# Four joins of a two-block transformer kernel in another order: weight splits, decays, experts' end, one-hot products

## What was changed

Feed-forwards: ScalarE casts weight parts 4 and 5 ahead of the root of the norm, not behind the first silu. Decays: the row's logits are transposed a column later, behind that column's second product, and what follows moves by a column too. Experts: the four products with ones of a step run in one piece behind the hidden rows' transpose, no longer one after each input chunk, over four banks in place of two; there is one more weight slot, lent separately, and two gather buffers, not three. At the experts' end the last pair's rows are copied and split half by half, partly straight from the bank; the first three weight parts of the feed-forward are split behind that; and `first3` runs the first tile's passes bank by bank, waiting for one weight half at a time.

```diff
+def first3(k, W, parts, banks, ws, xh, xl, r0, r1):
+    cols = list(enumerate(split(r0, r1)))
+    k.P.wait_ge(*parts.high.at(1))
+    for i, b in enumerate(banks):
+        k.P.wait_ge(*W.cast.at(i + 1))
+        for j, (c0, c1) in cols:
+            k.mm(k.ps[:, b + j, 0:c1 - c0], ws[i][0][0], xh[0][:, c0:c1], True, False)
+    k.P.wait_ge(*parts.low.at(1))
+    for i, b in enumerate(banks):
+        for j, (c0, c1) in cols:
+            k.mm(k.ps[:, b + j, 0:c1 - c0], ws[i][0][0], xl[0][:, c0:c1], False, False)
+    for i, b in enumerate(banks):
+        k.P.wait_ge(*W.rest.at(i + 1))
+        for j, (c0, c1) in cols:
+            k.mm(k.ps[:, b + j, 0:c1 - c0], ws[i][1][0], xh[0][:, c0:c1], False, False)
...
@@ class Experts
-        k.lend(*(x[:, 0:more - EARLY, :] for x in k.both("rmore", [128, more, SLOT], st)), *free)
+        both = k.both("rmore", [128, more, SLOT], st)
+        k.lend(*(x[:, 0:1, :] for x in both), route.rturn.at(4))
+        k.lend(*(x[:, 1:more - EARLY, :] for x in both), *free)
...
-        return {"x": (0, 0), "in": (2, 3), "h": (4, 4), "out": (6, 7), "to": (1, 5)}[what][e % 2]
+        if what == "to":
+            return (1, 3, 5, 7)[e % 4]
+        if what == "in" and e == 1:
+            return 3
+        return {"x": 0, "in": 2, "h": 4, "out": 6}[what]
...
             if e:
                 self.turn_pe(e - 1)
-                for n in self.steps(e)[3:]:
+                for n in self.steps(e):
                     self.to_pe(n)
...
-            if beside and c:
-                self.to_pe(beside[c - 1])
...
@@ Experts.act
             if e == NE:
-                for i in range(3):
-                    self.ahead.cast_act(i)
+                self.ahead.cast_act(0)
...
-                if p:
+                if e > NE - 2:
+                    A.wait_ge(*self.y_act.at(e))
+                    A.copy(self.yh[q % 2][p:p + 64, 0:512], self.yb[q % 2][p:p + 64, 0:512]).then_inc(self.high.next(), 1)
+                elif p:
...
+        self.ahead.cast_act(1)
+        self.ahead.cast_act(2)
...
@@ Experts.dve
+            if e == NE - 1:
+                V.tensor_scalar(self.to[:, 1, :], self.route.row, pair[:, NE // 2 - 1:NE // 2], None, ALU.is_equal).then_inc(
+                    self.ones.next(), 1)
...
             if e == NE:
-                for i in range(3):
-                    self.ahead.rest_dve(i)
-            if e:
+                self.first_rest_dve()
+                self.second_rest_dve()
+            elif e:
...
+    def second_rest_dve(self):
+        k, V = self.k, self.k.V
+        y, yh, yl = (x[1][64:128] for x in (self.yb, self.yh, self.yl))
+        out = k.ps[64:128, self.bank("out", NE - 1), :]
+        V.wait_ge(*self.outof.at(2 * NE))
+        V.tensor_copy(yh[:, 512:1024], out).then_inc(self.split.next(), 1)
+        V.wait_ge(*self.split.last())
+        V.tensor_tensor(yl[:, 512:1024], out, yh[:, 512:1024].bitcast(F32), SUB).then_inc(self.y_dve.next(), 1)
+        V.wait_ge(*self.high.at(NE // 2 + 1))
+        V.tensor_tensor(yl[:, 0:512], y[:, 0:512], yh[:, 0:512].bitcast(F32), SUB).then_inc(self.low.next(), 1)
...
@@ BlockEnd.dve
+        add(0)
         V.wait_ge(*self.mhigh.at(1))
...
-        add(0)
         add(1)
-        for m in range(6):
+        self.low_dve(0)
+        for i in range(3):
+            W.rest_dve(i)
+        add(2)
+        for m in range(1, 6):
...
@@ BlockEnd.pe, between_pe
-        for m in range(6):
+        for m in range(3):
             exp.to_pe(4 * NE - 8 + m)
...
-        if t in (1, 2):
-            self.exp.to_pe(4 * NE - 3 + t)
+        if 0 < t < 6:
+            self.exp.to_pe(4 * NE - 6 + t)
...
@@ Ffn.first_pe, Ffn.act
-                ws = [self.W.halves_pe(i) for i in range(3)]
-            ins = beside3(k, norm.parts, banks, ws, uh, ul, self.r0, L, t)
+                ws = [self.W.columns(i) for i in range(3)]
+                first3(k, self.W, norm.parts, banks, ws, uh, ul, self.r0, L)
+            else:
+                ins = beside3(k, norm.parts, banks, ws, uh, ul, self.r0, L, t)
...
+        W.ahead_act(0, 5)
         self.norm.root_act()
...
@@ Decays, ConvFourier.pe (act1, act2, dve1, dve2 move likewise)
+    def logits_pe(self):
+        k, P = self.k, self.k.P
         self.bank["logit"] = b = k.pair()
         P.wait_ge(*self.row_out.at(1))
...
+                if j == 1 and x == 0:
+                    dec.logits_pe()
...
-            if j == 1:
+            if j == 2:
                 dec.pe2()
```

More of the change, by code:

```diff
@@ L569, in halves_pe, with columns @@
         self.k.P.wait_ge(*self.rest.at(i + 1))
+        return self.columns(i)
+    def columns(self, i):
         n = self.size[i] // 128
@@ L1553, in __init__ @@
         sb("rpad", [128, (mix.oh_at - k.nc.sbuf_base) // 4])
-        self.raw, self.xg = mix.oh, sb("xg", [128, 3, D])
-        sb("rpad2", [128, D])
+        self.raw, self.xg = mix.oh, sb("xg", [128, 2, D])
         self.sent = k.uT.rearrange("p a c -> p (a c)")[:, 0:4 * D].rearrange("p (i d) -> p i d", i=4)
@@ L1833, in __init__ @@
         sig = k.sig
-        self.got = [sig.pdma(f"got{i}") for i in range(3)]
+        self.got = [sig.pdma(f"got{i}") for i in range(2)]
         self.xturn, self.hturn, self.into, self.outof = sig.pe("xturn"), sig.pe("hturn"), sig.pe("into"), sig.pe("outof")
@@ L1838, in __init__ @@
         self.prod, self.h_out, self.y_dve, self.low = sig.dve("eprod"), sig.dve("ehout"), sig.dve("ey"), sig.dve("eylow")
-        self.ones, self.added = sig.dve("eones"), sig.dve("eadded")
+        self.ones, self.added, self.split = sig.dve("eones"), sig.dve("eadded"), sig.dve("esplit")
         self.sigs = [self.added, self.outof, self.silu]
@@ L1855, in bank @@
             return 6 + e % 2
-        return {"x": (0, 0), "in": (2, 3), "h": (4, 4), "out": (6, 7), "to": (1, 5)}[what][e % 2]
+        if what == "to" and e >= 4 * NE - 8:
+            return 6 + e % 2
+        if what == "to":
[3 more added lines that the diff above has]
+        return {"x": 0, "in": 2, "h": 4, "out": 6}[what]
     def steps(self, e):
@@ L1882, in pe @@
                 self.product_pe("in", e, self.xT[:, e % 2], self.chunk_in(e), 4, self.x_out.at(e + 1), self.into,
-                                self.steps(e), self.prod.at(e + 1))
+                                self.prod.at(e + 1))
                 if e == 0:
                     self.nxt.meta_pe()
-            else:
-                for n in self.steps(e)[0:3]:
-                    self.to_pe(n)
             if e + 1 < NE:
@@ L1892, in pe @@
                 self.turn_pe(e - 1)
-                for n in self.steps(e)[3:]:
+                for n in self.steps(e):
                     self.to_pe(n)
                 self.product_pe("out", e - 1, self.hT[:, (e - 1) % 2], self.chunk_out(e - 1), 2, self.h_out.at(e),
-                                self.outof, (), self.y_act.at(e), self.y_dve.at(e))
+                                self.outof, self.y_act.at(e), self.y_dve.at(e))
     def to_pe(self, n):
@@ L1901, in to_pe @@
         if m == 0:
-            k.P.wait_ge(*self.low.at(q + 1))
+            k.P.wait_ge(*self.low.at(q + 2 if q == NE // 2 - 1 else q + 1))
             k.P.wait_ge(*self.ones.at(q + 1))
@@ L1912, in rows_pe, with product_pe @@
         q, p = e // 2, slice(64 * (e % 2), 64 * (e % 2) + 64)
-        k.P.wait_ge(*self.got[q % 3].at(16 * (q // 3 + 1)))
+        k.P.wait_ge(*self.got[q % 2].at(16 * (q // 2 + 1)))
         for x in range(8):
-            ins = k.P.transpose(k.ps[:, b, 64 * x:64 * x + 64], self.xg[p, q % 3, 128 * x:128 * x + 128], k.ident[p, p])
+            ins = k.P.transpose(k.ps[:, b, 64 * x:64 * x + 64], self.xg[p, q % 2, 128 * x:128 * x + 128], k.ident[p, p])
         ins.then_inc(self.xturn.next(), 1)
         k.give((b,), self.x_out.at(e + 1))
-    def product_pe(self, what, e, x, chunk, n, ready, used, beside, *free):
+    def product_pe(self, what, e, x, chunk, n, ready, used, *free):
         k, b = self.k, self.bank(what, e)
@@ L1987, in dve @@
         for e in range(NE + 1):
-            for n in self.steps(e)[0:3]:
-                self.add_dve(n)
             if e:
@@ L2016, in dve, with first_rest_dve @@
                         self.low.next(), 1)
+    def first_rest_dve(self):
+        k, V = self.k, self.k.V
+        y, yh, yl = (x[1][0:64] for x in (self.yb, self.yh, self.yl))
+        V.wait_ge(*self.y_dve.at(NE - 1))
+        V.tensor_copy(yh[:, 512:1024], y[:, 512:1024]).then_inc(self.split.next(), 1)
+        V.wait_ge(*self.split.last())
+        V.wait_ge(*self.high.at(NE // 2))
+        V.tensor_tensor(yl, y, yh.bitcast(F32), SUB).then_inc(self.low.next(), 1)
+    def second_rest_dve(self):
+        k, V = self.k, self.k.V
+        y, yh, yl = (x[1][64:128] for x in (self.yb, self.yh, self.yl))
+        out = k.ps[64:128, self.bank("out", NE - 1), :]
+        V.wait_ge(*self.outof.at(2 * NE))
+        V.tensor_copy(yh[:, 512:1024], out).then_inc(self.split.next(), 1)
```

(21 more changed lines are left out.)

## What the kernel has to compute

```python
def hierarchical_moe(v2d, ...):            # first block, 32 experts, top 2 of one group
    xb = v_pad[tok_b]                      # the rows of one expert
    a, u = jnp.split(xb @ w_e_in[e], 2, axis=-1)
    ys = (jax.nn.silu(a) * u) @ w_e_out[e] # times the gate, added to the token's row
...
def second_block(x, ...):
    h = h + 0.5 * rmsnorm(swiglu(rmsnorm(h, n[0]), ffn1_wi, ffn1_wo), n[1])
    h = h + rmsnorm(hybrid_mixer(rmsnorm(h, n[2]), ...), n[3])   # Fourier, short conv, delta net
    h = h + 0.5 * rmsnorm(swiglu(rmsnorm(h, n[4]), ffn2_wi, ffn2_wo), n[5])
...
    beta = sigmoid(b_logit)                # the delta net's decays, from 16 columns of w_in
    g = -exp(A_log) * softplus(a_logit + dt_bias)
```

## The kernel as it stood

| what | value |
|---|---|
| median of 3 runs (lowest to highest) | 2758.57 us (2757.43 to 2765.26) |
| the profiled execution's own time, and its span | 2761.96 us, 2760.6 us |
| TensorE (PE) busy | 2623.9 us, 95% |
| VectorE (DVE) busy | 1295.7 us, 47% |
| ScalarE (ACT) busy | 888.7 us, 32% |
| DMA moved | 381.57 MB, mean 138 GB/s |
| DMA in each 40 us stretch of 760 to 1200 us (experts) | 413 to 421 GB/s |
| PE busy in a 40 us stretch of the same time | 37.47 to 39.89 us |
| mean granted clock, share of full speed | 0.979 |

### Its profile

How to read it: one execution, slowest core, us unless ns; L and a number is a source line. 1 busy time by engine, 2 the same in 40 slices (tenths; PEclk the granted TensorE clock), 3 DMA queues, 4 the chain that set the end, 5 groups by cost and what they waited for, 6 DMA issues and landing times. The chain is left out here.

```text
span 2760.6 us, 37859 instructions
## 1 busy us (share of the span) xinstructions
PE 2623.9 (95%) x15898; PEld 2039.4 (74%) x15898; DVE 1295.7 (47%) x2274; ACT 888.7 (32%) x1319; POOL 149.6 (5%) x201
## 2 busy tenths in 40 slices
PE   8999999999899999999999999899999999799997
PEld 6778788767543333349999989788879776588885
DVE  4446566534433333355343465454544434643444
ACT  4334445333221111133222242445444322421322
POOL 0000000000100000000000000031230400000000
PEclk9999999999899999999999999999999999899998
DMA  4012121144599999963222222211111122222321
GB/s 142 16 63 70 54 61 58 51 144 138 204 416 420 420 420 420 421 256 119 88 92 92 78 82 70 94 58 51 58 58 46 63 92 93 86 98 92 99 86 59
DMA packets 78200, 381.57 MB, mean 138 GB/s; under 512 B 9944, under 2 KB 10200, under 8 KB 52816
## 3 DMA queue, kind: packets, MB, share of 16 engines
q1 hardware_dynamic: 71856, 357.14, 35.1%
q0 software_dynamic: 5456, 20.11, 1.9%
q10 hardware_dynamic: 720, 1.90, 0.2%
HBM read 372.67 MB, written 10.62 MB: 139 GB/s over the span
## 5 line engine op out<-in xcount | busy, mean ns | idle before, releaser
L208 PE MATMUL ps<-uh,ringr 128*128 128x264 f32 (+1 forms) x2256 | 558.3, 343 | 20.9 <-DVE ringr L553 13.7
L208 PEld LDWEIGHTS ps<-uh,ringr 128*128 128x128 f32 x2256 | 370.1, 191 | 68.5 <-issue 16.2
L208 PE MATMUL ps<-buh,ringr 128*128 128x512 f32 (+1 forms) x1312 | 349.2, 352 | 14.8 <-ACT hg L1177 8.9
L208 PE MATMUL ps<-uTr,ringr 128*128 128x512 f32 (+1 forms) x1136 | 353.3, 348 | 0.0
L553 DVE TENSOR_TENSOR ringr<-ring,ringr 128x1024 fp32r<-128x1024 f32 (+1 forms) x217 | 260.4, 1210 | 146.9 <-ACT ringr L547 146.4
L208 PEld LDWEIGHTS ps<-buh,ringr 128*128 128x128 f32 x1312 | 219.9, 190 | 47.4 <-issue 15.1
L547 ACT CAST ringr<-ring 128x1024 fp32r<-128x1024 f32 (+1 forms) x217 | 221.2, 1034 | 103.3 <-DMA ring<-in_w_fi 46.2
L208 PEld LDWEIGHTS ps<-uTr,ringr 128*128 128x128 f32 x1136 | 199.9, 191 | 23.0 <-issue 3.1
L2023 DVE TENSOR_TENSOR hT<-hT,ps 128x512 f32<-128x512 f32 x128 | 87.9, 688 | 183.5 <-PE ps L208 182.6
L208 PE MATMUL ps<-ful,ringr 128*128 128x264 f32 (+1 forms) x648 | 170.7, 324 | 0.0
L208 PE MATMUL ps<-fhh,ringr 128*128 128x264 f32 (+1 forms) x612 | 132.1, 321 | 0.0
(11 more groups left out here) (476 smaller groups left out, 4467.3 us busy)
## 6 DMA issues: line engine op xcount, KB each, us to landing
eahead<-in_w_ein SPq DMA_DIRECT2D x48, 1024.0 KB, 24.2
rmore<-in_w_ein SPq DMA_DIRECT2D x44, 1024.0 KB, 24.6
ring<-in_w_ein SPq DMA_DIRECT2D x36, 1024.0 KB, 25.8
ring<-in_w_fi SPq DMA_DIRECT2D x54, 512.0 KB, 3.8
rmore<-in_w_eout SPq DMA_DIRECT2D x26, 1024.0 KB, 26.5
eahead<-in_w_eout SPq DMA_DIRECT2D x22, 1024.0 KB, 26.2
fmore<-in_w_fi SPq DMA_DIRECT2D x34, 512.0 KB, 3.8
ring<-in_w_hg SPq DMA_DIRECT2D x32, 512.0 KB, 3.8
```

The costliest lines, as they stand in the source:

```text
L208: return self.P.matmul(out, lhsT, rhs, start=start, stop=stop, skip_group_check=True)
```

## Expected

TensorE was taken to bound the kernel outside the experts, standing still only at joins; 5.5 + 2 + 4 + 2 = 13.5 us faster gave 2745 us, range 2736 to 2756, with faster by over 0.3% at 0.78.

## Measured

New time over old: 1.0026, so close to no change.

The changed kernel took 2768.23 us (median of 20 runs, 2763.45 to 2773.66) and the kernel before 2763.02 us in 20 runs beside them (2757.17 to 2767.31). Run against run the ratio is 1.0026 with a 95% interval of 1.002 to 1.0033. On 2763 us that is 7.2 us slower (5.5 to 9.1); the two medians themselves lie 5.2 us apart. The prediction was 13.5 us faster.

A forecast was written before the change was run, and what follows sets the result against it.

The forecast's parts named there:

- The join from which most was expected: Second feed-forward, behind the norm's root: splitting weight parts 4 and 5 ahead lets TensorE start near 2389.2, 5.5 us less.
- The largest term: Both feed-forwards: weight parts 4 and 5 split ahead of the root save 5.5 us in the second, 2 us in the first.
- I count 4 of the 5.8 us: Decays: TensorE's 5.8 us wait for VectorE's row goes a column later; 4 us counted, as VectorE's next splits come under pressure.
- the pressure for which the forecast allowed 1.8 us: Decays, in the mixer: VectorE's splits for the next column come under more pressure, so only 4 of 5.8 us were counted.
- 2 us in all: Experts' end: copy, cast and rest behind the last product fall from 4.42 to about 2.2 us; 2 us gained in all.
- The rival that the three weight splits moved behind the copies were to blame: Experts' end, rival of a follow-up run: three splits of 3.5 us on VectorE make the sum late; wait stays 2.5 us or more.
- The forecast's own worry: VectorE's moved splits hold TensorE at both joins, giving back 4 + 4 us; part of the 2756 us case.
- The experts' loop itself gave nothing: Experts' loop: DMA queues run at 420 GB/s, so the last weights land when they did; banks, slot and buffers do not move that.
- The forecast's other case: Experts' end: ones no longer filling gaps between weight chunks add 0.75 us times four, 3 us, behind the last input product.

## Review

### Why the prediction was wrong

The main cause of the measured 7.2 us (5.5 to 9.1) is that TensorE waits anew behind two joins that the change did shorten: 3.6 us for the block's sum of squares, which came late because the last one-hot products stood behind five weight tiles, and 5.4 us for a bank that the decays' logits held, with 2.7 us for a weight split ahead of it. The join from which most was expected gave nothing to set against them, because it was not changed at all. With the decays a column later and nothing else the kernel is 2.8 us slower (0 to 5.2); with the experts' part and nothing else 3.9 us slower (1.7 to 6.4).

**The largest term, the feed-forwards' 5.5 and 2 of 13.5 us, rested on casts that were never issued.** The prediction took it that weight parts 4 and 5 would be split ahead of the norm's root. The call that should do it stops at a limit: it looks no further ahead than the slots that the ring still has when the program is built, which are four, and four parts were already cast. The trace shows the two casts where they had always been, at 2401.78 us behind the silu, after 10.72 us of idle ScalarE ahead of the root. This was to be had from the code before the run, by reading the loop's condition with the slot count at that point. The size for the second feed-forward (5.5 us) was right: with the two casts written out ahead of the root its wait fell from 7.75 to 2.58 us, where 2.2 had been forecast, and the stage from its first product to the end took 393.4 us in place of 398.4. That kernel was 2.2 us faster than before (4.7 faster to 0.3 slower), 9.4 us faster than the changed one. The traces place 5.0 of the 9.4 us in that stage; where the rest came from, beyond the uncertainty of some 2 us on each ratio, is open. The first feed-forward's 2 us were not won: its wait for a split was 0.3 us in the changed kernel, where TensorE came to it 3.6 us of waiting later, and 2.0 us again, as before the change, once that waiting was removed.

**The decays: the step "I count 4 of the 5.8 us" failed.** The 5.8 us wait for the row went, as forecast. VectorE is then late with a weight split (2.7 us), the pressure for which the forecast allowed 1.8 us. What it missed is a bank: the logits, transposed in the second column, sit in one of three bank pairs used in turn; two products later the column's small transform products come round to the same pair, and VectorE reads the logits only behind a whole convolution. TensorE stood 5.4 us for that. With the decays a column later and VectorE's first read of the logits moved ahead of the convolution the 5.4 us wait vanished, and the kernel was 6.6 us faster than before (4.1 to 9.4), not 2.8 slower. The 9.4 us between those two kernels are more than the 5.4 of the wait, and each ratio is uncertain by some 2.5 us; in the traces the mixer took 735.1 us with the logits read late, 730.2 with them read early and 734.8 before the change, so 4.9 of the 9.4 us are seen there. So the idea was sound, and the time was lost on who holds the bank.

**The experts' end: the step "2 us in all" failed, though the 2 us came.** The start of the last pair's one-hot products moved from 4.42 to 2.33 us behind the last expert product, as forecast. The prediction stopped there. Behind it, the last five one-hot products now stand one behind each of five weight tiles, each tile 2.9 us of TensorE; the last residual add follows the last of them, the squares and their sum on VectorE follow that add, and the sum ended 7.8 us later. In the kernel before it had been ready with 2.7 us to spare (1244.7 against 1247.4); now TensorE waited 3.6 us. With the same five products put behind three tiles and nothing else changed, the wait was gone and the kernel 5.8 us faster. Even so the forecast's 2 us did not reach the end: from the last expert product to the mixer that kernel took 408.7 us, the kernel before 408.8 and the changed one 412.8 (one execution of each). The rival that the three weight splits moved behind the copies were to blame falls with that run, since they stood in the same place. The forecast's own worry, VectorE's moved splits holding TensorE, was real but small: 0.62 us once in the changed kernel.

**The low clock adds to the wait for the sum.** Over 1240 to 1260 us (engine busy us, then granted clock, DMA share, GB/s) the kernel before and the changed one show:

```profile
1240.00:1260.00 20.00, 17.99 (x143) 17.30 (x143) 11.83 (x16) 6.42 (x8) 0.00 (x0) 1.00 0.44 144
```

```profile
1240.00:1260.00 20.00, 16.40 (x102) 14.72 (x101) 12.34 (x18) 7.68 (x12) 0.00 (x0) 0.83 0.23 79
```

The engine stood still for 3.6 us and then ran pairs of 264 columns in 0.64 us, not 0.41: the lower of its two levels, 1.2 GHz. A mean of 0.83 over 20 us is, as an estimate, 20 times 0.17, 3.4 us of full-speed work, of which some 0.5 us fall inside the wait; the rest comes on top of the 3.6 us. That price holds for this one execution: in the kernel with the experts' part alone the same wait left a mean of 0.91 over the same 20 us, 1.8 us. The Trainium skill, "TensorE: Matmul & The Clock Gate", Part 1, says that "the default state is throttled, and activity releases the throttle". The trace agrees: the granted clock was 0.66 from 1250 to 1260 us, and 1.00 again from 1260 to 1265, after TensorE had worked on; with the wait removed the same products took 0.41 us. In that kernel the clock fell to 0.70 a little later, from 1255 to 1260 us, behind the 2.0 us wait for a weight split; in the kernel before, the same 2.0 us wait left it at 1.00.

**What the forecast had right.** The experts' loop itself gave nothing, because the weights' transfers bound it at 420 GB/s. Between 800 and 1200 us the one-hot products in one run took 59.8 us of TensorE where they had taken 78.8 (224 and 216 matmuls), and the waits for expert weights rose from 6.3 to 24.4 us. First the group of these products in the kernel before and in the changed one (count, then busy us, mean ns, idle us before), then TensorE's waits in the one and in the other (total us, times, longest us), all for 800 to 1200 us:

```profile
L208 PE MATMUL ps<-eto,uTr 128*128 128x512 f32 x216 | 78.8, 446 | 0.0
```

```profile
L208 PE MATMUL ps<-eto,uTr 128*128 128x512 f32 x224 | 59.8, 409 | 0.0
```

```profile
PE ps L208 <- DMA eahead<-in_w_ein: 2.4, 4, 1.2
PE ps L208 <- DMA rmore<-in_w_ein: 2.0, 4, 0.9
PE ps L208 <- DMA ring<-in_w_ein: 1.9, 3, 1.0
```

```profile
PE ps L208 <- DMA eahead<-in_w_ein: 9.9, 18, 0.6
PE ps L208 <- DMA rmore<-in_w_ein: 9.4, 17, 0.9
PE ps L208 <- DMA ring<-in_w_ein: 5.1, 10, 0.6
```

What TensorE saved it spent waiting for the next chunk. From the router's first product to the end of the last expert product the traces show 503.5, 504.7 and 503.8 us in three kernels with the old loop and 503.9, 503.2, 504.0 and 505.3 us in four with the new one. The forecast's other case, that the one-hot products moved out of the gaps would add 3 us behind the last input product, is not in these numbers either. The loop by itself was not run.

### What to carry to other kernels

When a wait is removed at a join, follow each engine past it to the next thing that hangs on it: here an accumulation that had 2.7 us to spare, and a bank that a small result held until its reader had done a long piece of other work. A small result that holds a bank should be read ahead of long work on the reading engine, not behind it. And before a gain is counted, see from the code that the instruction is issued at all: a helper that looks ahead has limits of its own.

### What the runs showed that I had not expected

With one more weight slot, and two gather buffers in place of three, the first gather came later. The changed kernel had 10 transfers of 1 MB queued ahead of the first expert, not 9, and TensorE's wait for the first gathered rows rose from 3.0 to 4.7 us; in both traces the rows land as the queued weights run out (the kernel before: 306 GB/s from 744 to 748 us, 135 in the next 4, first rows used at 749.55; the changed one: 392 GB/s from 748 to 752 us, 18 in the next 4, first rows used at 753.51). That the gather stands behind the weights was not tested by a run. It cost nothing that the traces show: by the end of the last expert product the time since the router was the same (503.9 and 503.5 us).

Moving one add of 0.2 us on VectorE took 4.9 us off the mixer in the traces, and 9.4 us off the kernel by the two ratios, each of them uncertain by some 2.5 us, because that add gave a bank back.
